# One body for both layers, and four whole copies of an expert in place of branches around its parts

## The chip, the cores and the metric

One core of one Trainium2 chip runs the whole program. The metric is the device time of one execution in microseconds (us), the median of three runs.

## The reference

One inference step of a transformer with DEPTH = 2 layers over 384 tokens (128 of context, 256 latent) of width 1024. Cut to what matters here:

```python
for l in range(DEPTH):                       # weights p of layer l
    # for the context tokens, and for the latent tokens with their own conditioning
    mod = silu(cond) @ p['w_ada'] + p['b_ada']
    sh1, sc1, g1, sh2, sc2, g2 = split(mod, 6)
    h = rms_norm(x, norm1) * (1 + sc1) + sh1
    q, k, v, u, gates = split(h @ p['w_in'])         # windowed attention and a convolution module
    mix = (sigmoid(g_a) * attention(q, k, v) @ w_attn_proj
           + sigmoid(g_c) * conv_module(u) @ w_conv_proj) @ w_out
    x = x + g1 * mix
    h = rms_norm(x, norm2) * (1 + sc2) + sh2
    x = x + g2 * moe(h)     # 16 experts of 1024 x 512, group-limited, top 2 for each token
y = rms_norm(x, final_norm)
```

All of it is float32. The expert weights are 3 x 2 MB for each of 16 experts in each layer.

## The kernel before

The program is written engine by engine: five instruction streams, one each for PE (TensorE, matmuls), ACT (ScalarE), DVE (VectorE), POOL (GpSimd) and SP (issues the weight transfers). They are kept in step by semaphores that only count up, so each wait names the count that it waits for. Such counts are written with helpers like `use(stage, i, l)`, which returns a PSUM bank `b` and the count `l * PER[b] + (INIT[b] + n)`.

A layer runs in this order. First the modulation (`ada_group`, `mod_cols`) beside the first norm. Then the input projection (`qkv`, L728, and the split products of `u`, L763 to L765). Then attention in twelve units, with the gate products (L742) and more `ada` groups put between them as fillers, while DVE works through the convolution's taps (L1588). Then the output projections, the second norm and the router. DVE finds each token's two experts in a chain of small steps (L1710 to L1742), each of which waits for the one before it through the semaphore `chain`; PE sorts the tokens by expert (L926). Last come the 16 experts and the addition to `xT` (L1852).

All five streams loop over the layers with Python's `for l in range(DEPTH)`: the code of a layer is written out twice, and `l` is a constant in each.

The expert stage of PE is written out for experts 0 and 1; a hardware loop (`pe.Fori(1, NE // 2)`) with two experts in its body, an even and an odd one, does the other fourteen. The weights stand in a ring of six 1 MB slots for even experts and six tiles `odd` for odd ones. An expert whose rows are 64 or fewer is "small" (narrow): its products use half of the array's columns twice (L603) and its down product 64 columns (L635, 128x64). A wide one uses L606. Each engine learns the width at run time from the table `narrow_e` (`width_of`) and branches (`either`). For one expert PE does:

```python
products(0, 2, small)      # gate product, 32 matmuls in the trace if narrow, 16 if wide
sums_of_before(0)          # rows of the expert before go back to their tokens, L659
products(1, 3, small)      # up product
sums_of_before(1)
turn_own(); turn_hid(small)    # transposes, L614 and L621
sums_of_before(2)
down(small)                # down product, L635, 16 matmuls
```

The sums depend on the width of the expert before: 2 matmuls each if it was narrow, 4 if it was wide. Before: a branch on the expert's own width around all of this, and inside it a branch on the width before at each of the three sums. `down` waits in lines 625 to 631 for the copy `hidT` (ACT, L1085) to be there, for its two PSUM banks and for the weights. SP issues the next weights as soon as a slot's last reader is done.

Of the kernel before, what the change touches and what calls it, by code (L numbers as in the profile page):

```python
# [27 lines left out]
DEPTH = 2  # L28
# [102 lines left out]
def build(nc, A):  # L131
    USES, INIT, MOE_AT, PER = bank_table()
    ctx = ExitStack()
    with ctx:
# [140 lines left out]
        narrow_e = sb("narrow_e", [1, NE], I32)  # L275
# [101 lines left out]
        def trail(b, l, e, last=False):  # L377
            return l * PER[b] + ((INIT[b] + MOE_AT[b] + 2 * NE - 1) if last else e * 2 + (INIT[b] + MOE_AT[b] + 2))

        def width_of(eng, e):  # L380

            return eng.value_load(narrow_e[0:1, bass.ds(e, 1)], min_val=0, max_val=1)

        def either(eng, narrow, step):

            with eng.If(narrow > 0):
                step(True)
            with eng.Else():
                step(False)
            eng.nop()  # L390

        def by_width(eng, e, step):

            either(eng, width_of(eng, e), step)

        w_ada = A["w_ada"].rearrange("l (c k p) n -> l c p k n", c=2, p=P)
        w_in = A["w_in"].rearrange("l (k p) n -> l p k n", p=P)
# [36 lines left out]
        def _(sp):  # L434
# [22 lines left out]
                src = A["x_prompt"][0] if t == 0 else A["x_sample"][0, (t - 1) * P:t * P, :]  # L457
                sp.dma_start(nat[:, t, :], src).then_inc(x_in, 16)

            for l in range(DEPTH):  # L460
                for c in range(NCHUNKS):
                    s = c % SLOTS
                    if c < SLOTS:
# [106 lines left out]
        def _(pe):  # L570
# [9 lines left out]
            for i in range(6):  # L580
                b, n = init_use("x", i)
                begin(b, n)
                t, h = i // 2, i % 2
# [84 lines left out]
                pe.wait_ge(sq_sum, q + 1)  # L668
                pe.matmul(ps[:, b, 0:T], ones[:], rstd[:], start=True, stop=True).then_inc(full[b], 1)

            for l in range(DEPTH):

                b, n = use("params", 0, l)
                begin(b, n)
# [243 lines left out]
                for half_at in range(2):  # L918
                    for k in range(KD):
                        b, n = use("spread", half_at * KD + k, l)  # L920
                        begin(b, n)
                        for i in range(2 * NT):
                            t, part = i // 2, (nat_hi, nat_lo)[i % 2]
# [13 lines left out]
                def expert(e, pair, odd_one, before_e=None):  # L937
                    alone = before_e is None
                    if odd_one:
                        tiles, landed_s, land_at = odd, landed_odd, l * (16 * NE // 2) + (pair * 16 + 16)  # L940
                    else:
                        tiles, landed_s, land_at = ring, landed, l * (16 * SLOT_USES) + (pair * 16 + 16 * (NCHUNKS // SLOTS + 1))
                    products, turn_own, turn_hid, down = expert_parts(
                        lambda b: expert_use(b, l, e), lambda b: lead(b, l, e, alone), freed, full, tiles, landed_s, land_at,
                        half, own_r, l * NE + (e + 2), xg_r, l * (NE + 1) + (e + 2))

                    def sums(t, small):
                        if not alone:
                            back(t, lambda b: expert_use(b, l, before_e), lambda b: trail(b, l, before_e), freed, full, small)

                    width = width_of(pe, e)
                    width_before = None if alone else width_of(pe, before_e)

                    def sums_of_before(t):
                        if not alone:
                            either(pe, width_before, lambda small_before: sums(t, small_before))

                    def whole(small):
                        products(0, 2, small)
                        sums_of_before(0)  # L960
                        products(1, 3, small)
                        sums_of_before(1)
                        turn_own()
                        turn_hid(small)
                        sums_of_before(2)
                        down(small)

                    either(pe, width, whole)

                def last_sums(small):  # L970
                    for t in range(NT):
# [35 lines left out]
                for i in range(6):  # L1007
                    b, n = use("y", i, l)
                    begin(b, n)
                    t, h = i // 2, i % 2  # L1010
# [15 lines left out]
            for i in range(6):  # L1026
                b = i % 3
                pe.wait_ge(freed[b], DEPTH * PER[b] + INIT[b] + i // 3)
                t, h = i // 2, i % 2
# [6 lines left out]
        def _(act):  # L1036
# [57 lines left out]
                    a, z = (64 * h, 64 * h + 64) if small else (0, P)  # L1094
                    act.activation(orow_hi[a:z, 512 * h:512 * h + 512], ps[a:z, 5 + h, :], ACT.Copy).then_inc(hi_s, 1)  # L1095

            for l in range(DEPTH):
                act.dma_start(cache_v[:], A["cache_v"][0, bass.ds(l, 1)].rearrange("o t h d -> (o t) (h d)")).then_inc(cache_in, 16)
                act.dma_start(cache_k[:], A["cache_k"][0, bass.ds(l, 1)].rearrange("o t h d -> (o t) (h d)")).then_inc(cache_in, 16)

# [16 lines left out]
                for i in range(9):  # L1117
                    b, n = use("qkv", i, l)
                    act.wait_ge(full[b], n + 1)
                    c, t = i // 3, i % 3  # L1120
# [215 lines left out]
        @block.gpsimd  # L1336
        def _(pool):
            pool.memset(ident[:], 0.0).then_inc(chain_p, 1)
            pool.memset(ones[:], 1.0).then_inc(consts, 1)
            pool.memset(before[:], 1.0).then_inc(chain_p, 1)  # L1340
            pool.memset(sel[:], 0.0).then_inc(chain_p, 1)
            pool.memset(mask[:], 0.0).then_inc(chain_p, 1)
            pool.wait_ge(chain_p, 4)
            pool.affine_select(out=ident[:], in_=ident[:], compare_op=ALU.not_equal, fill=1.0, base=0,
                               pattern=[[-1, P]], channel_multiplier=1).then_inc(consts, 1)

            pool.affine_select(out=before[:], in_=before[:], compare_op=ALU.is_gt, fill=0.0, base=0,
                               pattern=[[1, P]], channel_multiplier=-1).then_inc(consts, 1)

            pool.affine_select(out=mask[:, 0, 0:TL], in_=mask[:, 0, 0:TL], compare_op=ALU.is_ge, fill=NEG, base=P,  # L1350
                               pattern=[[-1, TL]], channel_multiplier=1).then_inc(consts2, 1)
            pool.affine_select(out=mask[:, 1, 0:TL], in_=mask[:, 1, 0:TL], compare_op=ALU.is_ge, fill=NEG, base=0,
                               pattern=[[1, TL]], channel_multiplier=-1).then_inc(consts2, 1)

            for j in range(4):
                pool.affine_select(out=sel[:], in_=sel[:], compare_op=ALU.not_equal, fill=1.0, base=-32 * j,
                                   pattern=[[-1, 2]], channel_multiplier=1).then_inc(chain_p, 1)
                pool.wait_ge(chain_p, 5 + j)
            pool.iota(down_i[:], pattern=[[0, NT], [-1, NE]], base=NE, channel_multiplier=0,
                      allow_small_or_imprecise_dtypes=True).then_inc(consts2, 1)  # L1360
            pool.iota(down_g[:], pattern=[[0, NT], [-1, NG]], base=NG, channel_multiplier=0,
                      allow_small_or_imprecise_dtypes=True).then_inc(consts2, 1)
            pool.memset(zero16[:], 0.0).then_inc(consts2, 1)

            for l in range(DEPTH):

                pool.wait_ge(k_pre, l + 1)
                pool.dma_start(A["new_k"][0, bass.ds(l, 1)].rearrange("o t h d -> (o t) (h d)"), qkv[:, 0, 512:640]).then_inc(kv_out, 16)
                pool.dma_start(A["new_v"][0, bass.ds(l, 1)].rearrange("o t h d -> (o t) (h d)"), qkv[:, 0, 640:768]).then_inc(kv_out, 16)


                pool.wait_ge(h_r, l * (2 * KD) + 2 * KD)
                settle(pool)
                pool.iota(count768, pattern=[[1, ROWS]], base=0, channel_multiplier=0,
                          allow_small_or_imprecise_dtypes=True).then_inc(counts_r, 1)
                pool.iota(count64.rearrange("p (u n) -> p u n", u=2), pattern=[[0, 2], [1, P // 2]], base=0, channel_multiplier=0,
                          allow_small_or_imprecise_dtypes=True).then_inc(counts_r, 1)
                pool.memset(sortedT[:, :, ROWS:PLACES], 0.0).then_inc(ends_zero, 1)
            pool.wait_ge(kv_out, 32 * DEPTH)
# [3 lines left out]
        def _(dve):  # L1383
# [95 lines left out]
                    dve.scalar_tensor_tensor(sums, ps[:, b, :], weight[:, t, bass.ds(at, 1)], sums,  # L1479
                                             ALU.mult, ALU.add).then_inc(fr[b], 1)  # L1480

            for l in range(DEPTH):
                steps[0] = 0

                def link(ins):
                    steps[0] += 1
                    ins.then_inc(chain, 1)
# [414 lines left out]
```

## Time and profile before

| | |
|---|---|
| median of 3 runs | 1285.12 us (1284.44 to 1289.71) |
| the profiled execution's own time | 1285.12 us |
| its span | 1283.4 us |
| PE busy | 1167.6 us (91%), 6178 matmuls |
| DVE, ACT busy | 700.7 us (55%), 431.0 us (34%) |
| moved by DMA | 305.23 MB, mean 238 GB/s |

The span runs from the first to the last recorded instruction. Register instructions, branches and waits don't count as busy. "Idle before" a group names what ended the wait ahead of it, and "issue" stands where the profile shows nothing that was waited for. A weight load (PEld) goes ahead of each matmul. A float32 matmul of the program is two passes, that is two matmuls and two weight loads of the trace; the transposes and the fp32r sums are one.

### The profile page before, as it was taken

The numbers are of one execution on the slowest core, as the hardware profiler recorded it, in microseconds if no ns is written. First come the engines' busy times: TensorE is split into PE (matmuls) and PEld (weight loads), VectorE is DVE, ScalarE is ACT, GpSimd is POOL, SyncE is SP. The second block draws the span as 40 slices with busy tenths as digits, with TensorE's granted clock in tenths as the row PEclk, the third lists the DMA queues.
The fourth block names the chain that finished last, engine by engine and source line by source line (L and its number), as shares of the span: only waits on it lengthen the run. The fifth ranks groups of instructions, "written<-read, shape, count | busy, mean of one in ns | idle before, by whom it ended". The sixth has DMA issues, their size and how long they took to land.

```text
span 1283.4 us, 18479 instructions
## 1 busy us (share of the span) xinstructions
PE 1167.6 (91%) x6178; PEld 764.3 (60%) x6179; DVE 700.7 (55%) x1425; ACT 431.0 (34%) x769; POOL 9.7 (1%) x30
## 2 busy tenths in 40 slices
PE   5999999999589999999799999999966999999983
PEld 2797555679374455555469755557946455455543
DVE  4464877674642245454656378867556154245455
ACT  2424545442332122222252355435333122122224
POOL 1000000000000000000000000000000000000000
PEclk8899999999789999999789999999987999999996
DMA  8742654535328889999783255552530899989931
GB/s 312 243 135 90 230 176 168 189 101 188 113 85 343 313 319 423 422 422 422 269 293 104 98 197 197 197 197 79 186 137 32 286 408 421 365 318 423 422 141 49
DMA packets 101966, 305.23 MB, mean 238 GB/s; under 512 B 7136, under 2 KB 47824, under 8 KB 77328
## 3 DMA queue, kind: packets, MB, share of 16 engines
q1 hardware_dynamic: 99248, 301.62, 62.9%
q10 hardware_dynamic: 2528, 2.50, 0.6%
q8 instruction: 41, 0.67, 0.2%
q0 software_dynamic: 128, 0.26, 0.1%
q14 instruction: 21, 0.17, 0.0%
HBM read 302.53 MB, written 1.84 MB: 237 GB/s over the span
## 4 chain that ended last, share of the span: by engine, by line
PE 82%; DVE 9%; ACT 4%; issue 3%; DMA 2%; SPq 0%; DVEq 0%; ACTq 0%
PE ps L742 15%; PE ps L603 15%; PE ps L635 10%; PE ps L728 5%; PE ps L606 5%; PE ps L659 5%; PE ps L763 4%; PE ps L764 4%; PE ps L765 3%; PE ps L926 3%; PE ps L689 3%; PE ps L833 2%; PE ps L701 2%; PE ps L808 1%; PE ps L878 1%
## 5 line engine op out<-in xcount | busy, mean ns | idle before, releaser
L742 PE MATMUL ps<-hT,ring 128*128 128x384 f32 x512 | 173.7, 493 | 0.0
L1479 DVE SCALAR_TENSOR_TENSOR nat<-ps,qT,nat 128x512 f32<-128x512 f32 x192 | 132.8, 745 | 47.2 <-PE ps L659 46.4
L1588 DVE SCALAR_TENSOR_TENSOR conv<-ub,dw,conv 128x414 f32<-128x414 f32 x240 | 136.5, 642 | 0.0
L742 PEld LDWEIGHTS ps<-hT,ring 128*128 128x128 f32 x512 | 95.5, 192 | 66.5 <-issue 7.3
L603 PE MATMUL ps<-ring,xgT 128*64 128x256 f32 x896 | 104.1, 385 | 2.0 <-issue 2.0
L603 PE MATMUL ps<-odd,xgT 128*64 128x256 f32 x832 | 95.2, 381 | 0.0
L603 PEld LDWEIGHTS ps<-ring,xgT 128*64 128x64 f32 x896 | 68.9, 138 | 39.1 <-issue 14.5
L603 PEld LDWEIGHTS ps<-odd,xgT 128*64 128x64 f32 x832 | 63.1, 137 | 34.0 <-issue 11.8
L1471 DVE TENSOR_TENSOR orow_hi<-ps,orow_hi 64x512 fp32r<-64x512 f32 x54 | 37.2, 689 | 84.2 <-ACT orow_hi L1095 83.3
L1460 DVE TENSOR_TENSOR hid<-silu,ps 128x256 f32<-128x256 f32 (+1 forms) x32 | 14.8, 463 | 125.0 <-PE ps L603 62.8
L659 PE MATMUL ps<-orow_hi,ownT 128*128 128x512 f32 x192 | 73.5, 467 | 7.2 <-DVE orow_hi L1471 4.5
L1085 ACT ACTIVATE hidT<-ps 128x256 f32<-128x256 f32 (+1 forms) x32 | 13.4, 418 | 181.6 <-PE ps L621 181.6
L635 PE MATMUL ps<-odd,hidT 128*64 128x512 f32 (+1 forms) x256 | 68.8, 597 | 4.3 <-ACT hidT L1085 4.1
L728 PE MATMUL ps<-ring,hT 128*128 128x256 f32 x288 | 67.0, 397 | 3.2 <-DVE hT L1435 3.2
L635 PE MATMUL ps<-ring,hidT 128*64 128x512 f32 (+1 forms) x256 | 65.4, 597 | 4.6 <-ACT hidT L1085 4.3
L1095 ACT ACTIVATE orow_hi<-ps 64x512 fp32r<-64x512 f32 (+1 forms) x64 | 37.9, 593 | 92.5 <-PE ps L635 91.9
L728 PEld LDWEIGHTS ps<-ring,hT 128*128 128x128 f32 x288 | 57.6, 201 | 11.9 <-issue 3.3
L689 PE MATMUL ps<-ring,condT 128*32 128x512 f32 x384 | 50.6, 647 | 4.1 <-DMA ring<-in_w_ada 4.1
L659 PEld LDWEIGHTS ps<-orow_hi,ownT 128*128 128x128 f32 x192 | 30.4, 194 | 35.3 <-issue 30.0
L635 PEld LDWEIGHTS ps<-odd,hidT 128*64 128x64 f32 (+1 forms) x256 | 25.1, 146 | 41.0 <-issue 39.9
L1082 ACT ACTIVATE silu<-ps 128x256 f32<-128x256 f32 (+1 forms) x32 | 13.4, 418 | 103.9 <-PE ps L603 68.1
L763 PE MATMUL ps<-merged_hi,w_hi 128*128 128x384 f32 x128 | 43.6, 341 | 4.8 <-DVE merged_lo L1666 4.8
(260 smaller groups left out, 1908.5 us busy)
## 6 DMA issues: line engine op xcount, KB each, us to landing
ring<-in_w_ada SPq DMA_DIRECT2D x48, 1024.0 KB, 8.1
odd<-in_w_e_up SPq DMA_DIRECT2D x32, 1024.0 KB, 11.1
ring<-in_w_e_gate SPq DMA_DIRECT2D x32, 1024.0 KB, 10.1
odd<-in_w_e_gate SPq DMA_DIRECT2D x32, 1024.0 KB, 10.7
ring<-in_w_e_up SPq DMA_DIRECT2D x32, 1024.0 KB, 10.6
ring<-in_w_e_down SPq DMA_DIRECT2D x32, 1024.0 KB, 9.3
odd<-in_w_e_down SPq DMA_DIRECT2D x32, 1024.0 KB, 10.3
ring<-in_w_in SPq DMA_DIRECT2D x30, 1024.0 KB, 5.5
```

The lines of the kernel that those rows point to most:

```text
L603: last = pe.matmul(ps[64 * hh:64 * hh + 64, b, 0:256], xgT[:, k, 0:64], tiles[s][:, o + hh * 256:o + (hh + 1) * 256], start=(k == 0), stop ...
L606: last = pe.matmul(ps[:, b, :], xgT[:, k, :], tiles[s][:, o:o + DE], start=(k == 0), stop=(k == KD - 1))
L635: last = pe.matmul(ps[a:z, 5 + h, :], rows, w, start=(k == 0), stop=(k == KE - 1))
L659: last = pe.matmul(ps[:, b, :], ownT[:, t * P:(t + 1) * P], rows[:, 512 * h:512 * h + 512], start=rows is parts[0], stop=rows is parts[-1])
L689: last = pe.matmul(ps[32 * k:32 * k + 32, b, :], condT[:, 4 * cc + k, :], ring[c % SLOTS][:, k * 512:(k + 1) * 512], start=(cc == 0), stop ...
L728: last = pe.matmul(ps[:, b, 0:256], hT[:, k, t * P:(t + 1) * P], ring[q % SLOTS][:, k * 256:(k + 1) * 256], start=(k == 0), stop=(k == KD ...
L742: last = pe.matmul(ps[:, b, 0:T], ring[c % SLOTS][:, o:o + P], rhs(k), start=(k == 0), stop=(k == k_tiles - 1))
L763: pe.matmul(ps[:, b, 0:T], upper, hi[:, k, 0:T], start=(k == 0), stop=False)
L764: pe.matmul(ps[:, b, 0:T], upper, lo[:, k, 0:T], start=False, stop=False)
L765: last = pe.matmul(ps[:, b, 0:T], lower[:, o:o + P], hi[:, k, 0:T], start=False, stop=(k == k_tiles - 1))
L1479: dve.scalar_tensor_tensor(sums, ps[:, b, :], weight[:, t, bass.ds(at, 1)], sums, ALU.mult, ALU.add).then_inc(fr[b], 1)
L1588: dve.scalar_tensor_tensor(conv[:, i, :], src, w, conv[:, i, :], ALU.mult, ALU.add).then_inc(tapped, 1)
```

## The change

The five layer loops become hardware loops: one body, and `l` is a value in a register. On PE the three branches around the sums go; in their place a branch on the width before is put directly inside the branch on the own width, ahead of all work, so that each of the four pairs of widths has a whole copy of the expert's instructions. `by_width` is now one function that loads the width and branches.

```diff
-        def width_of(eng, e):
-            return eng.value_load(narrow_e[0:1, bass.ds(e, 1)], min_val=0, max_val=1)
-        def either(eng, narrow, step):
+        def by_width(eng, e, step):
+            narrow = eng.value_load(narrow_e[0:1, bass.ds(e, 1)], min_val=0, max_val=1)
             with eng.If(narrow > 0):
                 step(True)
             with eng.Else():
                 step(False)
             eng.nop()
-        def by_width(eng, e, step):
-            either(eng, width_of(eng, e), step)
...
-            for l in range(DEPTH):
+            with sp.Fori(0, DEPTH) as l:
...
-            for l in range(DEPTH):
+            with pe.Fori(0, DEPTH) as l:
...
-                    width = width_of(pe, e)
-                    width_before = None if alone else width_of(pe, before_e)
-
-                    def sums_of_before(t):
-                        if not alone:
-                            either(pe, width_before, lambda small_before: sums(t, small_before))
-
-                    def whole(small):
+                    def whole(small, small_before):
                         products(0, 2, small)
-                        sums_of_before(0)
+                        sums(0, small_before)
                         products(1, 3, small)
-                        sums_of_before(1)
+                        sums(1, small_before)
                         turn_own()
                         turn_hid(small)
-                        sums_of_before(2)
+                        sums(2, small_before)
                         down(small)
 
-                    either(pe, width, whole)
+                    if alone:
+                        by_width(pe, e, lambda small: whole(small, None))
+                    else:
+                        by_width(pe, e, lambda small: by_width(pe, before_e, lambda small_before: whole(small, small_before)))
...
-            for l in range(DEPTH):
+            with act.Fori(0, DEPTH) as l:
...
-            for l in range(DEPTH):
+            with pool.Fori(0, DEPTH) as l:
...
-            for l in range(DEPTH):
-                steps[0] = 0
-
+            with dve.Fori(0, DEPTH) as l:
```

## Rows read from the trace of the kernel before

**Rows 1.** The page's chain of waits: shares of the span by engine.

```profile
PE 82%; DVE 9%; ACT 4%; issue 3%; DMA 2%; SPq 0%; DVEq 0%; ACTq 0%
```

**Rows 2.** Busy time by stretch: from:to, length, engines (xinstructions), clock, DMA share, GB/s.

```profile
0.00:376.00 376.00, 335.56 (x1667) 243.88 (x1669) 236.25 (x500) 152.74 (x276) 6.80 (x25) 0.94 0.49 166
113.00:257.00 144.00, 143.87 (x698) 83.13 (x699) 109.87 (x230) 74.44 (x148) 0.00 (x0) 1.00 0.51 176
320.00:376.00 56.00, 37.57 (x184) 29.18 (x183) 35.69 (x110) 20.55 (x36) 1.87 (x3) 0.79 0.20 71
460.00:620.00 160.00, 156.72 (x1089) 91.72 (x1087) 78.70 (x143) 39.55 (x70) 0.00 (x0) 1.00 1.01 413
620.00:653.00 33.00, 23.79 (x140) 13.17 (x136) 23.13 (x55) 8.94 (x17) 0.00 (x0) 0.78 0.74 258
```

**Rows 3.** DMA queues from 0 to 376 us: packets, MB, share of 16 engines.

```profile
q8 instruction: 13, 0.21, 0.2%
```

**Rows 4.** Waits of PE by line: us in total, times, longest us.

```profile
PE ps L606 <- issue: 4.6, 2, 2.6
PE ps L603 <- issue: 2.0, 1, 2.0
```

**Rows 5.** Timeline of PE, 426 to 435 us: start, us, line, idle before.

```profile
427.17 3.65 PE L635 MATMUL ps<-ring,hidT 128*64 128x512 f32 x16
433.39 1.84 PE L606 MATMUL ps<-odd,xgT 128*128 128x512 f32 x2 [2.57 <-issue]
```

**Rows 6.** DMA queues from 428.9 to 433.3 us.

```profile
q8 instruction: 1, 0.02, 1.4%
```

**Rows 7.** Timeline of all engines at the border between the layers.

```profile
631.17 6.29 DVE L1852 SCALAR_TENSOR_TENSOR xT<-ps,mod,xT 128x128 f32<-128x128 f32 x24 [1.87 <-PE ps L1018]
...
638.47 3.42 ACT L1057 ACTIVATE mix<-xT 128x384 f32<-128x384 f32 x8 [15.80 <-issue]
...
653.66 33.92 PE L728 MATMUL ps<-ring,hT 128*128 128x256 f32 x144 [1.87 <-DVE hT L1435]
```

**Rows 8.** Timeline of experts 0 and 1 of layer 0, outside the expert loop.

```profile
388.40 0.38 ACT L1085 ACTIVATE hidT<-ps 128x256 f32<-128x256 f32 x1 [4.08 <-PE ps L621]
...
388.83 3.65 PE L635 MATMUL ps<-ring,hidT 128*64 128x512 f32 x16 [0.47 <-ACT hidT L1085]
...
408.52 0.60 ACT L1085 ACTIVATE hidT<-ps 128x512 f32<-128x512 f32 x1 [8.24 <-PE ps L621]
...
409.17 7.13 PE L635 MATMUL ps<-odd,hidT 128*128 128x512 f32 x16 [0.31 <-ACT hidT L1085]
```

**Rows 9.** Timeline of a narrow expert inside the expert loop.

```profile
487.05 3.65 PE L603 MATMUL ps<-ring,xgT 128*64 128x256 f32 x32
...
490.63 0.73 PE L659 MATMUL ps<-orow_hi,ownT 128*128 128x512 f32 x2
...
491.30 3.67 PE L603 MATMUL ps<-ring,xgT 128*64 128x256 f32 x32
...
496.29 0.38 ACT L1085 ACTIVATE hidT<-ps 128x256 f32<-128x256 f32 x1 [5.09 <-PE ps L621]
...
497.05 3.65 PE L635 MATMUL ps<-ring,hidT 128*64 128x512 f32 x16 [0.33 <-ACT hidT L1085]
...
500.51 3.65 PE L603 MATMUL ps<-odd,xgT 128*64 128x256 f32 x32
```

**Rows 10.** Timeline of DVE in the routing: two chained steps.

```profile
347.65 0.21 DVE L1725 TENSOR_TENSOR rb<-ra,r 128x48 f32<-128x48 f32 x1
347.89 0.21 DVE L1726 TENSOR_TENSOR rb<-rb,down_i 128x48 f32<-128x48 f32 x1
```

**Rows 11.** Chain in order of time: gate products of the wide experts.

```profile
392.49 7.06 PE ps L606 x16
...
433.39 8.83 PE ps L606 x16
...
992.66 8.81 PE ps L606 x16
1085.81 7.06 PE ps L606 x16
...
1109.94 6.87 PE ps L606 x16
```

**Rows 12.** DMA queues from 450 to 620 us.

```profile
q1 hardware_dynamic: 10129, 68.27, 98.4%
q14 instruction: 1, 0.01, 0.0%
```

## The prediction

> **What bounds the kernel now.** I read the page's chain of waits first. TensorE (PE) carries 82% of it, VectorE and ScalarE 13%, and 3% is "issue", time in which an engine waited for nothing that the profile shows [rows 1]. So a change pays or costs where it touches PE, or the serial stretches in which PE waits. The table by stretches says where those are [rows 2]: in the attention stretch PE is busy 143.87 of 144 us, in the expert loop 156.72 of 160, at the full clock in both. Around the routing (320 to 376) it is busy 37.57 of 56, and at the border between the layers (620 to 653) 23.79 of 33. There VectorE and ScalarE set the pace, and the reader is to see that every added delay counts there. DMA is at its ceiling in the expert loop (413 GB/s, share 1.01), yet no row of PE's waits there names a DMA.
>
> The diff computes nothing new. It changes how the program is laid out and what the sequencers do between the instructions of the five engines. So the views that matter are the instruction queues and the gaps between instructions.
>
> **Part 1: one body for both layers.** The five layer loops become hardware loops. Three things follow.
>
> *Fetching.* PE's instructions come over queue q8, 16 KB to a packet. In the first 376 us it moved 13 packets [rows 3] while PE shows 1667 matmuls and 1669 weight loads [rows 2], so one packet holds some 257 of these records. Fetching runs along with the work and hides: in the attention stretch PE has no gap. The border is another matter. Now the second layer's code follows the first's in order; after the change each engine jumps back over its whole layer, some 13 packets and more for PE, and must fetch where it lands. In the expert stage PE has three gaps without a releaser: 2.0 us at the stage's start in either layer, and one of 2.57 us [rows 4]. The last is a long jump. PE's last matmuls of expert 2 begin at 427.17 and last 3.65 us; the first of expert 3 begins at 433.39, after 2.57 us with no releaser [rows 5], and inside that gap q8 moves one packet [rows 6]. The jump there goes over the narrow half of the odd expert. So a missed jump costs between 2.57 us (what showed) and 6.22 us (433.39 less 427.17, if all the time behind the matmuls was the jump's). At the border the chain is: last xT update of VectorE ends at 637.46, ScalarE's squares begin at 638.47, PE's 144 matmuls of qkv at 653.66 [rows 7]. ScalarE and VectorE both jump after that last update, and nothing else runs to cover them. I take the middle, 4.4 us, once (there is one back edge in two layers). Bounds 0 (if the jump were already fetched) and 6.2.
>
> *Waits.* Every wait value of the form l*PER+... was a constant and is now worked out in a register. For PE the trace shows both kinds at one place, the handoff from ScalarE's hidT copy to PE's down product. In the experts outside the loop the copy ends at 388.78 and 409.12 and PE starts at 388.83 and 409.17, 0.05 us later [rows 8]. Inside the expert loop, where the values depend on e, it ends at 496.67 and PE starts at 497.05, 0.38 us later [rows 9]. Four waits lie there (line 625 to 631), so a register value costs a tenth of a microsecond or less, where its wait ends last. VectorE's chained steps run at one per 0.24 us with 0.21 us of work each [rows 10]; the register step behind each can run while that one executes, so I put these at nothing, with that execution as cover. The taps of the convolution last longer still and PE covers them. Left are handoffs between engines with two or more waits, in the serial stretches: I take 25 a layer at 0.1 us, 2 x 2.5 = 5 us. In the expert stage each value gains the term in l; I take 0.1 us for each of 30 experts, 3 us. Bounds 0, and 0.33 us in both (50 x 0.33 + 30 x 0.33 = 26 us).
>
> *Transfers.* SP's issues get register addresses and its own jump back. The ring loads of a layer's first chunks are issued from 612 on and used from 638 on, so a delay of up to 6 us is covered. The same holds for POOL, which only waits.
>
> **Part 2: four whole copies of an expert.** Per expert PE now takes one branch on e's width and three on the width of the expert before. After the change it takes two, and each of the four pairs has its own full copy.
>
> What goes: two branches an expert. Does one show? A narrow expert runs 487.05 to 500.51, 13.46 us [rows 9]. Behind the down product lie two value loads, a branch and half the time the loop's back edge; the 16 matmuls take 500.51 - 497.05 = 3.46 us, and the first product follows without a gap. So PE's queue hides a branch. The sums do cost something at their edges (491.30 - 490.63 = 0.67 us for two matmuls, of which a 128x512 matmul in the down product takes 0.22), 0.1 to 0.24 us at each of four edges; the branch and the change of instruction form fall together there. The form stays, and since the head's branch hides, I put this gain at nothing. If it were all the branches', the gain would be 4 x 0.2 x 30 = 24 us.
>
> What comes: length. A narrow half has 85 matmuls in the trace's counting (32 + 32 + 16 + 5), a wide half 55, and the sums of an expert 6 or 12. The two experts of the loop body have 2 x (85 + 18 + 55 + 18) = 352 matmuls now and 2 x (91 + 97 + 61 + 67) = 632 after, that is 704 and 1264 records, 2.7 and 4.9 packets, with register instructions on top. Now the longest jump passes 103 matmuls (0.8 packet); after, leaving the first copy passes 225 (1.75 packets), reaching a wide copy 188 (1.5). The packet next in order no longer contains the target, so nearly each first visit should stall. Which first visits occur follows from the widths [rows 11]: in layer 0 experts 1 and 3 are wide, in layer 1 experts 0, 6 and 7. I count expert 1, the odd head after 2, and 3 in layer 0; the loop head, the odd head, the loop's tail and 6 in layer 1: seven, one of which exists today. Expert 7 comes behind a wide one whose down product lasts 7 us and covers it. Six more at the 2.57 us that showed gives 15.4 us; at 6.2 us each, 37. Below: 0, if what is one packet further on is fetched in time. I take the low price since a narrow down product (3.65 us) stands before each, as in the row.
>
> After its first visit a copy should stay. Today's body of 2.7 packets and more goes round without a single packet on q8 from 450 to 620 [rows 12].
> The Trainium skill has a rule that speaks against this change (Runtime: NRT & Kernel Launch, instruction fetch mechanics): "A taken branch whose target isn't in the current 2-page window forces a DMA fetch". By two pages of 16 KB today's loop would already fetch in each round, and the trace disagrees: none on q8. The same section gives PE more room than the others, 128 KiB; by that 4.9 packets stay too.
>
> **Sum.** 1285.1 (the profiled execution, which is also the median; its span is 1283.4) + 4.4 + 5 + 3 + 15.4 - 0 = 1312.9, so 1313 us.
>
> **Rivals.**
> 1. *The longer body does not stay.* Some or all packets are fetched again in each round. For it: 4.9 packets plus register instructions is beyond anything the trace shows as kept. Against: nothing is fetched today at 2.7. From 30 experts, at 2.57 us each 77 us, at 6.2 us 186 us: 1375 to 1485. Chance 0.09. It is also what the skill's two-page rule would do here.
> 2. *The stalls are few.* The fetch runs far enough ahead, or two of the seven share a packet, and register waits hide: +0 to +6 us, 1285 to 1291. For it: long stretches without a gap, and in layer 1 today no such stall at all [rows 4]. Chance 0.10.
> 3. *The removed branches were the gap at the sums* (the other side). Up to 24 us of gain at the edges L603 to L659 and back, against 13 to 28 us of cost; it decides from about 0.7 us an expert with the costs at half of what I take: 1285 - 24 + 14 = 1275. Against it is the head without a gap. Chance 0.07.
> The forecast, stalls at first visits with a delayed border and slower handoffs, has 0.74.
>
> **How the numbers follow.** The likeliest case goes from 1291 to 1345: its low end is half the stalls and little else, its high end 37 + 6 + 15. A range of 1289 to 1345 leaves out rivals 1 and 3 and a part of 2. A measurement of this kernel tells a change from none at about 0.5% (6.4 us). Slower is the forecast (nearly all of it), rival 1 and a little of 2: 0.83. Same is most of rival 2 and a margin of the forecast: 0.10. Faster is rival 3: 0.07.
>
> **What would show it.** Gaps on PE without a releaser of 2.5 to 6 us at experts 1 and 3 of layer 0 and 2 to 4 and 6 of layer 1, and none in the last eight experts of a layer; q8 in the expert loop quiet after those (rival 1: packets in every round). From the last xT update to PE's first qkv matmul, now 16.2 us, some 20. A steady narrow expert, now 13.46 us, at 13.5 to 13.6 (rival 3: under 13). The copy of hidT to the down product at 0.4 to 0.5 us. Wrong I would be by the number of stalls and their price, the largest term and read from a single gap.

## The result, and the profile after

The change makes the kernel slower: 1328.99 us median (1322.96 to 1335.97, 4 runs) against 1284.78 for the kernel before (1283.81 to 1289.71), ratio 1.0338 with a 95% interval of 1.0275 to 1.0401. The forecast was 1313 us in a range of 1289 to 1345. The profiled execution of the kernel after took 1332.29 us, its span is 1330.7 us, and its TensorE clock was granted at 0.938 in the mean (0.948 before).

The page after, engines and instruction queue q8 (columns: busy us, share of the span, instructions; then packets, MB, share of 16 engines; q8 moved 41 packets before):

```profile
PE 1176.6 (88%) x6178; PEld 764.8 (57%) x6179; DVE 701.7 (53%) x1425; ACT 433.7 (33%) x771; POOL 9.7 (1%) x30
...
q8 instruction: 52, 0.85, 0.3%
...
PE 80%; DVE 7%; issue 6%; ACT 4%; DMA 1%; ACTq 0%; DVEq 0%; SPq 0%
```

The work is the same: 6178 matmuls on either side. The chain's share of "issue" doubled, 3% to 6% [rows 1]. Two engines show a little more busy time: ACT has two instructions more, and PE 9.0 us more with the same matmuls. Both come back below.

First the stretches, since a total says nothing of place (columns as in [rows 2]; the windows are moved to the same work where the program runs later):

```profile
113.00:257.00 144.00, 142.71 (x692) 82.33 (x693) 107.34 (x228) 72.96 (x149) 0.00 (x0) 0.99 0.53 181
320.00:376.00 56.00, 37.10 (x182) 28.58 (x182) 36.60 (x113) 19.64 (x34) 1.86 (x3) 0.79 0.23 79
...
381.00:441.00 60.00, 53.17 (x242) 27.07 (x243) 13.87 (x25) 10.52 (x17) 0.00 (x0) 0.91 0.82 308
...
460.00:641.00 181.00, 176.30 (x1147) 100.62 (x1145) 84.15 (x151) 43.49 (x77) 0.00 (x0) 1.00 0.98 399
```

Attention and routing stand as before [rows 2], and so does the expert loop from 460 on: PE is busy 97% of it at the full clock. What is left is the first third of the expert stage and the border. From the starts and ends of the matmuls, the whole execution divides like this (us):

| | start to first qkv | to first expert product | expert stage | last down to last xT | xT to qkv | to first expert product | expert stage | tail |
|---|---|---|---|---|---|---|---|---|
| before | 41.0 | 337.5 | 242.9 | 16.0 | 16.2 | 339.0 | 250.3 | 40.5 |
| after | 41.8 | 339.4 | 259.6 | 15.7 | 21.0 | 338.7 | 273.8 | 40.7 |

The two expert stages cost 16.7 and 23.5 us, 40.2 together, and the border 4.8. The first two columns are no evidence: over the runs of this study they vary by several us, also between kernels whose code is the same there.

The chain of waits of the kernel after, in order of time, shows where the 40 us lie:

```profile
391.79 3.65 PE ps L628 x16
395.44 5.29 issue
400.73 9.48 PE ps L599 x16
...
438.01 3.58 PE ps L628 x16
441.60 10.34 issue
451.94 9.47 PE ps L599 x16
...
1055.92 3.39 issue
1059.31 3.67 PE ps L596 x32
...
1072.96 6.37 issue
1079.33 6.33 PE ps L596 x32
...
1095.63 7.06 issue
1102.69 6.59 PE ps L596 x32
...
1129.04 3.65 PE ps L628 x16
1132.69 7.08 PE ps L599 x16
```

L628 is the down product (L635 before), L599 and L596 the wide and the narrow gate product (L606 and L603). There are five gaps, each between an expert's last matmul and the next one's first, and only where a copy runs for the first time in its layer: expert 1 (395), expert 3 (441), then in layer 1 experts 2, 3 and 4. They add up to 5.29 + 10.34 + 3.39 + 6.37 + 7.06 = 32.45 us, against the single 2.57 before [rows 5]. Expert 6 of layer 1, wide for the first time inside the loop, has none (1132.69).

Second, see what follows a gap. An undisturbed wide gate product takes 7.06 us [rows 11], here 9.48 and 9.47; a narrow one takes 3.65 [rows 9], here 6.33 and 6.59. The granted clock says why (window right after the second gap):

```profile
451.94:461.40 9.46, 9.46 (x17) 4.23 (x18) 0.00 (x0) 0.00 (x0) 0.00 (x0) 0.75 0.22 69
```

PE is busy all the time and has a mean clock of 0.75, between its two levels of 1.2 and 2.4 GHz, after having stood still for 10.34 us; further on it is 1.00 again. While the two slowed narrow products run it is 0.57 and 0.55. Summed over the five first products: 2.4 + 2.4 + 0.1 + 2.7 + 3.0, less the 1.8 us that the old gap cost in the same way (8.83 against 7.06, [rows 11]), is 8.8 us. That is PE's 9.0 us of added busy time. Gaps and clock together: 29.9 + 8.8 = 38.7 of the 40.2 us.

Inside the longest gap the instruction queue q8 moves three packets. In the gaps of 5.29, 6.37 and 7.06 us it moves two each; the one of 3.39 us has none inside, the last packet came 1.4 us before it. From 475 to 640 us, with every copy of layer 0 visited that the widths ask for, none of q8. First the longest gap, then that stretch:

```profile
q8 instruction: 3, 0.05, 1.7%
```

```profile
q1 hardware_dynamic: 10255, 67.67, 99.9%
q14 instruction: 2, 0.02, 0.0%
```

The border after (timeline; [rows 7] before), and under it queue q14 from 656 to 661 us:

```profile
652.82 3.70 DVE L1839 SCALAR_TENSOR_TENSOR xT<-ps,mod,xT 128x128 f32<-128x128 f32 x14
...
660.57 1.28 ACT L1046 ACT_TABLE_LOAD   x1 [18.51 <-issue]
661.86 3.42 ACT L1046 ACTIVATE mix<-xT 128x384 f32<-128x384 f32 x8
...
677.49 2.96 PE L721 MATMUL ps<-ring,hT 128*128 128x256 f32 x8 [1.37 <-DVE hT L1424]
```

```profile
q14 instruction: 3, 0.02, 1.6%
```

The last xT update ends at 656.52. ScalarE's squares begin at 661.86, 5.34 us later; before it was 638.47 - 637.46 = 1.01. Of this delay 1.28 us is a table load that was not there, the first instruction of the new loop body: it is one of ACT's two added instructions (the other is the same load at 16.93 us, where the body begins for layer 0). The rest is a late start, 4.05 us behind the xT update. q14 moves three packets here; in the same place before it moves none.

Last the steady narrow expert, and the handoff of hidT in it (timeline):

```profile
492.87 3.62 PE L596 MATMUL ps<-odd,xgT 128*64 128x256 f32 x32
...
502.09 0.38 ACT L1074 ACTIVATE hidT<-ps 128x256 f32<-128x256 f32 x1 [5.05 <-PE ps L614]
...
502.82 3.65 PE L628 MATMUL ps<-odd,hidT 128*64 128x512 f32 x16 [0.34 <-ACT hidT L1074]
506.27 3.65 PE L596 MATMUL ps<-ring,xgT 128*64 128x256 f32 x32
```

506.27 - 492.87 = 13.40 us, 13.46 before [rows 9]; from hidT's end (502.47) to the down product 0.35, 0.38 before. These are single experts; most narrow ones behind a narrow one take 13.41 us before and 13.43 after, with 0.33 and 0.34 us at the handoff. Taken together, the registers in the wait values and the removed branches change nothing here. That each does nothing does not follow, and the two halves below show otherwise.

### The profile page after: what moved, and what is told of

Same layout as the page of the kernel before. It is cut to its first block, busy times and chain, and to the rows that moved or that the text cites. A ratio compares the mean times of both kernels' runs of the same rounds, so it can differ in the third digit from the quotient of the medians.

```text
span 1330.7 us, 20238 instructions
## 1 busy us (share of the span) xinstructions
PE 1176.6 (88%) x6178; PEld 764.8 (57%) x6179; DVE 701.7 (53%) x1425; ACT 433.7 (33%) x771; POOL 9.7 (1%) x30
## 4 chain that ended last, share of the span: by engine, by line
PE 80%; DVE 7%; issue 6%; ACT 4%; DMA 1%; ACTq 0%; DVEq 0%; SPq 0%
PE ps L596 15%; PE ps L735 14%; PE ps L628 10%; PE ps L599 6%; PE ps L721 5%; PE ps L652 4%; PE ps L756 3%; PE ps L757 3%; PE ps L758 3%; PE ps L919 3%; PE ps L682 3%; PE ps L694 2%; PE ps L826 2%; PE ps L801 1%; PE ps L871 1%
## 5 line engine op out<-in xcount | busy, mean ns | idle before, releaser
L596 PE MATMUL ps<-ring,xgT 128*64 128x256 f32 x896 | 107.1, 393 | 12.5 <-issue 12.5
L596 PE MATMUL ps<-odd,xgT 128*64 128x256 f32 x832 | 97.9, 388 | 6.4 <-issue 6.4
L596 PEld LDWEIGHTS ps<-ring,xgT 128*64 128x64 f32 x896 | 68.5, 141 | 53.3 <-issue 29.0
L596 PEld LDWEIGHTS ps<-odd,xgT 128*64 128x64 f32 x832 | 64.1, 140 | 42.3 <-issue 20.7
L628 PE MATMUL ps<-odd,hidT 128*64 128x512 f32 (+1 forms) x256 | 68.8, 597 | 5.1 <-ACT hidT L1074 5.0
L628 PE MATMUL ps<-ring,hidT 128*64 128x512 f32 (+1 forms) x256 | 65.4, 597 | 5.7 <-ACT hidT L1074 5.7
L599 PE MATMUL ps<-odd,xgT 128*128 128x512 f32 x96 | 47.1, 648 | 15.6 <-issue 15.6
L628 PEld LDWEIGHTS ps<-odd,hidT 128*64 128x64 f32 (+1 forms) x256 | 25.1, 146 | 41.8 <-issue 40.7
```

The costliest lines, as they stand in the source:

```text
L596: last = pe.matmul(ps[64 * hh:64 * hh + 64, b, 0:256], xgT[:, k, 0:64], tiles[s][:, o + hh * 256:o + (hh + 1) * 256], start=(k == 0), stop ...
L599: last = pe.matmul(ps[:, b, :], xgT[:, k, :], tiles[s][:, o:o + DE], start=(k == 0), stop=(k == KD - 1))
L628: last = pe.matmul(ps[a:z, 5 + h, :], rows, w, start=(k == 0), stop=(k == KE - 1))
```

## The experiments

Each is compared with the kernel before on the same chip (1283.5 to 1284.4 us), with its interval. In the diffs "after" or "before" is the kernel that was edited.

### The two halves of the change

**copies**: after, with the layers written out again.

```diff
-            with pe.Fori(0, DEPTH) as l:      # the same for sp, act, pool, dve
+            for l in range(DEPTH):
```

> The four whole copies alone; the layers stay written out twice. Theory A (PE stalls while it fetches code at the first visit to each copy, and then runs at the lower clock for a while): most of the loss is here. The expert stages took 40 us longer in the trace of the changed kernel, so I expect 1285 + 30 to 45, about 1323 us, with gaps of 3 to 10 us without a releaser at some four to six expert starts and none after each copy's first visit. Theory B (the layer loops and their register waits cost it): 1285 to 1293 us.

**loops**: before, with `Fori(0, DEPTH)` on all five engines and nothing else.

> The layer loops alone; the branches around the sums stay. Theory A: the border between the layers costs 4.4 us as in the changed kernel, the waits 2 to 3 us, and the short copies still stall once or twice: 1289 to 1298 us, about 1292. Theory B: 1315 to 1330 us.

Measured: copies 1315.53 us, ratio 1.0260 [1.0238, 1.0281]; loops 1298.45, ratio 1.0114 [1.0097, 1.0132]. The excesses of 31 and 14 us add up to 45.5, the change has 44.2: the two halves nearly add. The waits of PE for nothing, first in copies, then in loops (total us, times, longest):

```profile
PE ps L596 <- issue: 20.6, 4, 9.4
PE ps L599 <- issue: 16.8, 3, 10.5
```

```profile
PE ps L606 <- issue: 7.9, 3, 3.1
PE ps L603 <- issue: 3.0, 2, 2.0
```

With copies the five gaps are there (4.26, 10.48, 2.78, 9.36, 6.51), and the border is as it was, 16.2 us. With loops one gap comes to expert 1 of layer 0 (3.09 us) and the border is 20.96. Loops lies just past the upper end of what was expected of it; that gap is one piece that the sum for it lacked.

The steady narrow expert of copies (timelines of PE and ScalarE) shows what the kernel after hides:

```profile
484.24 3.62 PE L596 MATMUL ps<-odd,xgT 128*64 128x256 f32 x32
...
493.45 0.38 ACT L1074 ACTIVATE hidT<-ps 128x256 f32<-128x256 f32 x1 [5.08 <-PE ps L614]
...
493.89 3.65 PE L628 MATMUL ps<-odd,hidT 128*64 128x512 f32 x16
497.38 3.62 PE L596 MATMUL ps<-ring,xgT 128*64 128x256 f32 x32
```

The expert takes 13.14 us and the down product starts 0.05 us behind hidT. The usual values of the four kernels, for narrow experts behind narrow ones:

| | branches at the sums | `l` in the wait values | narrow expert | hidT to down product |
|---|---|---|---|---|
| before | yes | no | 13.41 | 0.33 |
| copies | no | no | 13.13 | 0.05 |
| loops | yes | yes | 13.43 | 0.34 |
| after | no | yes | 13.43 | 0.34 |

All of these experts stand in the expert loop, so their wait values depend on e as well. With that alone the handoff is 0.05 us. Either the branches or the layer term on top make it 0.33, and both together make it no longer. Expert 1 of layer 0 stands outside the loop, with no e in its values, and fits: 0.05 us with the branches alone (before), 0.05 with the layer term alone (after), 0.33 with both (loops). So of these three things (branches, e, `l`) one alone costs nothing and two together show. Why is not settled here. The removed branches are worth 0.28 us an expert in copies, some 7 us in the 25 experts whose handoff shortens (an estimate from these rows), and in the kernel after the layer term in the waits takes the same amount back. The sums of PE's waits for hidT at the down product agree: 8.4 us before, 2.1 in copies, 10.7 after. Where no sums stand ahead of the down product to cover it, the layer term shows alone: expert 0 of layer 0 has a handoff of 0.05 us before and 0.33 after.

**loops_pe** and **loops_ad**: before, with the hardware loop on PE alone, and on ScalarE and VectorE alone.

> Only PE's layer loop; the other four engines keep their layers written out. If the border's delay comes from ScalarE and VectorE (my step in the prediction), the span from the last xT update to PE's first qkv matmul stays within 2 us of 16.2 us and the time is 1285 to 1291. If PE's own jump back sets it, that span is about 20 us and the time 1289 to 1294.

> Only the layer loops of ScalarE and VectorE. If the border's delay comes from these two: last xT update to first qkv matmul about 20 us, time about 1290. If from PE: 16 to 17 us and 1285 to 1287. Register waits of these two engines in the rest of a layer: no more than 1 us a layer by what the changed kernel's trace shows between the first qkv matmul and the first expert (339 us in both).

Measured: loops_pe 1294.22 us, ratio 1.0071 [1.0052, 1.0089]; loops_ad 1289.84, ratio 1.0047 [1.0028, 1.0067]. The squares and the first qkv at the border, in loops_pe and then in loops_ad:

```profile
649.88 3.41 ACT L1057 ACTIVATE mix<-xT 128x384 f32<-128x384 f32 x8 [15.63 <-DVE xT L1852]
...
665.91 24.40 PE L728 MATMUL ps<-ring,hT 128*128 128x256 f32 x100 [1.64 <-DVE hT L1435]
```

```profile
641.72 1.28 ACT L1057 ACT_TABLE_LOAD   x1 [18.73 <-issue]
643.02 3.41 ACT L1057 ACTIVATE mix<-xT 128x384 f32<-128x384 f32 x8
...
658.71 31.49 PE L728 MATMUL ps<-ring,hT 128*128 128x256 f32 x137 [1.37 <-DVE hT L1435]
```

From the last update of xT (648.86 and 637.79) to qkv: 17.05 us with PE's loop, 20.92 with the other two, 16.2 before. So the border's cost is that of ScalarE's and VectorE's loops, where nothing covers it; PE's own loop costs 0.8 us there, beside their work. Which of the two engines has the larger part these runs do not tell, apart from ScalarE's table load. The total of loops_pe was above what was expected: its expert stages cost 6 and 2 us with a gap of 3.44 at expert 1 of layer 0. That is the same first-visit gap as in loops, so it belongs to PE's code and not to the border.

### Is it length or the nested branches?

**dead**: before, with a third, whole copy of the expert behind a condition that is never met, in both halves of each expert but the first. `dead` makes the same products, transposes and down product, with the sums of a narrow expert before.

```diff
                         down(small)
+                        if not alone:
+                            with pe.If(width > 1):
+                                dead(small)
+                            pe.nop()
...
```

> The kernel before, with its three branches around the sums, plus one copy of the narrow and one of the wide expert that is never run, placed behind each live one under a branch on a width above 1. The loop body has about as much code as the changed kernel's. Theory A (code to be jumped over is what costs): gaps without a releaser at first visits and 1300 to 1325 us though nothing more is executed than one untaken branch an expert. Rival (what costs is how the branches are nested and taken, not the length of code between them): 1285 to 1290 us.

Measured: 1325.27 us (1324.18 to 1328.83), ratio 1.0335 [1.0308, 1.0362]. PE's waits:

```profile
PE ps L603 <- issue: 24.9, 4, 8.8
PE ps L606 <- issue: 17.0, 3, 10.7
```

Gaps of 4.25, 10.74, 8.81, 8.82 and 5.26 us, at the same five places as after the change. Here the three branches at the sums are kept, the nesting by pairs of widths is absent, and the layers are written out; what is added is one branch an expert and instructions that never run, between those that do. The branch by itself costs nothing that shows: the steady narrow expert stays at 13.41 us. The code costs 41.8 us, nearly as much as the whole change, and in the expert stages alone 44.7 us. This is the clearest finding: what costs is code that lies between the instructions that run, although it never runs. Whether a gap follows the distance of a single jump or how much of the body is not yet there, these kernels don't separate, as both grew together.

### Does a longer body stay?

**over**: after, with two more whole copies of the narrow expert behind each expert of the loop, never run. Each expert also takes one value load and one branch more.

```diff
+                            never = pe.value_load(narrow_e[0:1, bass.ds(e, 1)], min_val=0, max_val=3)
+                            with pe.If(never > 1):
+                                whole(True, True)
+                                whole(True, True)
+                            pe.nop()
...
```

> The changed kernel plus two more narrow copies behind each expert of the loop that are never run. The body grows from 5.8 to 8.9 packets of 256 instructions. If PE keeps eight packets, as the copies' stalls at first visits only and the silence after them suggest for 5.8, some packets are fetched again in every round: at least one stall of 3 to 7 us in each of 14 rounds on top, 1400 us or more. If it keeps more than nine, only the jumps at first visits grow: 1325 to 1345.

Measured: 1719.3 us (2 runs), ratio 1.3396 [1.3356, 1.3437]. The chain of waits in the middle of the expert loop, and queue q8 from 475 to 800 us:

```profile
594.08 17.13 issue
611.21 5.09 PE ps L596 x32
...
626.27 11.13 issue
637.40 2.82 PE ps L596 x11
```

```profile
q8 instruction: 60, 0.98, 1.5%
```

Now nearly every expert in the loop is preceded by a wait, most of them of 10 to 18 us, the extremes being 4.1 and 22.1. Counted in the instructions of the program, at 256 to a packet, the loop's body on PE is 3.4 packets before, 5.8 after, some 6.0 in dead and 8.9 here. Up to 6.0 nothing is fetched again (dead, too, moves no packet of q8 from 475 to 640 us). At 8.9 the 60 packets come in some 11 experts, 11 packets a round, so everything is. The limit lies between, and the first rival would have been right for a body half as long again, though at a higher price than its 2.57 to 6.2 us an expert. These sizes of the body in packets are my count of the program; the traces show only the matmuls and weight loads among them. The Trainium skill gives PE's instruction memory as 128 KiB, 2048 instructions in blocks of 256 (Runtime: NRT & Kernel Launch, Instruction fetch mechanics); these four kernels agree with it, and not with that section's window of two pages.

### Does the place decide?

**slot** and **slot_far**: before, with the loop's head put at instruction slot 65, or 190, of its block of 256.

```diff
-                with pe.Fori(1, NE // 2) as i:
+                with nc.Fori(1, NE // 2, engines=[pe.engine], head_slot={pe.engine: 65}) as i:
```

> The kernel before with the expert loop's first instruction placed at slot 65 of a fetch block in both layers, so that the odd expert's wide half no longer starts in the packet after the next. Theory A: the one gap of 2.57 us before expert 3 of layer 0 goes, and with it the 1.8 us by which its first product ran slower than later ones: 1281 to 1283 us. Rival (that gap has another cause): 1285.

> The kernel before with the expert loop's first instruction at slot 190 of a fetch block in both layers. By the program's own counting the loop of layer 1, which shows no gap, starts near there, that of layer 0 near slot 55. Theory A with placement: the gap before expert 3 of layer 0 goes, none comes in layer 1: 1279 to 1282 us. If which visit stalls depends on more than the loop's place (the pattern of widths, what was fetched ahead of the loop), gaps of 1.5 to 5 us stay or appear elsewhere: 1284 to 1295.

Measured: slot 1294.19 us, ratio 1.0081 [1.0061, 1.0100]; slot_far 1284.86, ratio 1.0008 [0.9988, 1.0028]. Timeline of PE in layer 1 of slot:

```profile
1040.73 6.00 PE L603 MATMUL ps<-ring,xgT 128*64 128x256 f32 x32 [4.41 <-issue]
...
1058.17 2.16 PE L603 MATMUL ps<-odd,xgT 128*64 128x256 f32 x18 [1.48 <-issue]
```

No instruction of the work differs from before, yet layer 1 has two gaps that it did not have. In layer 0 the wait before expert 3 falls to 1.09 us, but one of 2.37 us comes in the middle of its gate product, after 9 of 16 matmuls, where the code has no branch. So a stall comes at a place in the code, and not only at a branch. The product behind layer 1's first gap takes 6.00 us where 3.65 is normal, the clock again. With slot 190 layer 1 has none and layer 0's gap stays at 2.79, although it was expected to go. So the place decides some stalls, by up to 10 us, but I could not say beforehand which.

### Can hints to the fetch take it away?

**hint**: after, with a prefetch hint for the jump back of the layer loops. **hint_odd**: before, with the hint for the odd expert's branch set at the start of the even one. **hint_out**: after, with the four copies ending in one common place and a hint, at each copy's start, for the jump to it.

```diff
# hint
-            with pe.Fori(0, DEPTH) as l:      # the same for sp, act, dve
+            with nc.Fori(0, DEPTH, engines=[pe.engine], hint_back_edge=True) as l:
# hint_odd
+                    at = pe.mark_branch_hint_location()
                     expert(i * 2, i, False, i * 2 - 1)
-                    expert(i * 2 + 1, i, True, i * 2)
+                    expert(i * 2 + 1, i, True, i * 2, at)   # its branch on the width gets branch_hint(at)
...
# hint_out, in each copy
+                        mark = eng.mark_branch_hint_location()
                         step(a == 1, b == 1)
+                        eng.br(end).branch_hint(mark)
```

> The changed kernel with a prefetch hint for the layer loops' jump back, on PE, ScalarE, VectorE and SP. If the border's 4.4 us is the fetch of the jump's target and the hint brings it in time, last xT update to first qkv matmul falls from 20.8 to about 16.5 us and the time by 4 us against the changed kernel (1329), to about 1325. If the hint is spent or dropped on the way (the inner loops and branches lie between it and the jump), nothing changes: 1323 to 1336.

> The kernel before with one prefetch hint in each layer's expert loop: at the top of the even expert it names the branch to the odd expert's wide half. Theory A: the gap of 2.57 us before expert 3 of layer 0 goes and its products run at full speed (another 1.8 us): 1284 falls to 1279 to 1281. If a hint spoils the fetch of the packet next in order, new gaps appear where the branch isn't taken: 1284 to 1300. Rival (gap not from the fetch): 1284.

> The changed kernel with the same nested branches, but one common end for the four copies of an expert and at each copy's start a prefetch hint for the jump to that end. The jumps into a copy stay without a hint. Theory A: of the changed kernel's gaps, those after a copy that is left over two or three others go (before experts 2, 3 and 4 of layer 1: 3.4, 6.4 and 7.1 us, and half of the 10.3 us before expert 3 of layer 0), those on the way in stay (5.3 us before expert 1, the other half before expert 3): 1329 falls by 15 to 25 us to 1304 to 1314. If hints don't act in time, 1323 to 1336.

Measured: hint 1332.81 us, ratio 1.0373 [1.0346, 1.0400]; hint_odd 1284.49, ratio 1.0006 [0.9987, 1.0025]; hint_out 1345.73, ratio 1.0472 [1.0439, 1.0505]. The border in hint:

```profile
661.01 1.28 ACT L1046 ACT_TABLE_LOAD   x1 [16.85 <-DVE dw L1480]
...
676.88 13.48 PE L721 MATMUL ps<-ring,hT 128*128 128x256 f32 x48 [1.96 <-DVE hT L1424]
```

The last xT ends at 659.10 here, so xT to qkv is 17.78 us, 3.2 less than after the change. The table load starts 1.9 us after xT, not 4.05, and from 658.5 to 663.5 us q14 moves one packet, where it moved three at the border of the kernel after. Nothing but a hint to the fetch was added, so instructions that came late were 3.2 us of the border's 4.8. The whole does not get faster by it: 3.2 us is 0.25%, under what these runs can tell, and part of it goes again at the end. Behind the last down product hint takes 42.6 us, 1.9 more than after, with a gap of 2.28 us without a releaser that after doesn't have. The hints in the expert stage fail. In hint_odd the gap is still 2.94 us, and hint_out has seven gaps where after has five:

```profile
PE ps L619 <- issue: 22.7, 4, 9.8
PE ps L616 <- issue: 20.5, 5, 5.3
```

Its q8 moves 58 packets in all. Why a hint works over a whole layer and not within one or two experts these runs do not settle.

**after_again**: the kernel after once more, as the measure for the others.

> The changed kernel unchanged, beside the two others on the same chip: 1323 to 1336 us, the same five gaps in the expert stages, 32 us together within 4.

Measured: 1332.67 us, ratio 1.0376 [1.0347, 1.0405], gaps 5.42, 10.16, 3.69, 5.66 and 6.99: the places are fixed, the prices move by some tenths.

No version beat both kernels.

## Why the prediction was right or wrong

The main mechanism was right: stalls on first visits in the expert stage and a delayed border. That the steady rounds stand as they did was forecast too, nearly, but two of its terms cancel there that had been sized wrongly, and this was luck. The sum of 28 us fell short of the 44 measured, and its terms were off in both directions.

- **Removed branches at nothing: right for the whole, wrong for the step.** In copies they are worth 0.28 us an expert, some 7 us, all at the handoff of hidT (0.33 to 0.05 us). The prediction looked at the branch behind the down product, which PE's queue does hide, and took that for all of them. Rival 3's 24 us and its expert under 13 us are excluded, also by copies (13.13); a gain of its kind is real, and less than a third as large.
- **The border at 4.4 us: held in size (4.8), and two of its parts were not seen.** It was priced as a missed jump of PE's kind; PE's is 0.8 (loops_pe). The cost is ScalarE's and VectorE's (loops_ad), and 1.28 of it is a table load at the head of the body, which is no fetch. That the middle of two bounds came so near is luck.
- **Register waits at 5 + 3 us: wrong in both parts.** The 5 us of the serial stretches did not come: from qkv to the first expert product layer 1 takes 338.7 us, 339.0 before. In the expert stage they cost nothing beside the branches (loops) and some 7 us without them (after against copies), where 3 stood. The steady expert did not reach the 13.5 to 13.6 us forecast, nor its handoff 0.4 to 0.5. The step that failed read 0.38 against 0.05 us in two kinds of experts [rows 8, rows 9] as the price of a value that depends on e, and added a price for each further term. Copies has the same dependence on e and a handoff of 0.05: the 0.33 us comes only where the branches at the sums and the e in the values meet, and the layer term on top of both adds nothing.
- **The number of first-visit stalls: nearly.** Of the places named, expert 1 and expert 3 of layer 0 stalled, the latter by the order of the code holding two jumps (out of expert 2's copy, into expert 3's wide one) in one gap of 10.34 us, and in layer 1 the loop's head, the odd head and the loop's tail. Expert 6 of layer 1 was forecast to stall and didn't; in hint_out it does (5.52 us). Which first visit stalls depends on where the code lies (slot), and that was beyond the argument by distance.
- **The price of a stall at 2.57 us: wrong, the largest error.** The four single gaps average 5.5 us, the double one takes 10.34; 29.9 us more than before where 15.4 stood. The upper bound in the prediction, 6.22 us a jump, was nearer than the low one. The single row that set the price came from a jump of 0.8 packet, with one packet on q8 in its gap. The prediction itself worked out that the new jumps pass 1.5 to 1.75 packets, and still gave them the short jump's price; two packets come in each of three of the gaps and three in the longest.
- **A missing term: the clock after a gap, 8.8 us.** It stood in the rows (8.83 against 7.06 after today's gap, [rows 11]) and was not made a term of the sum.
- **"After its first visit a copy stays": held,** at 5.8 packets by the program's count. Over shows that rival 1 is real at 8.9.
- **Rival 2, few stalls,** is excluded by the five gaps.

With the terms as measured, in the profiled executions: 1285.1 + 4.8 (border) + 0 (registers and removed branches, which cancel) + 29.9 (gaps) + 8.8 (clock) = 1328.6, and the profiled execution took 1332.29. Of the rest of 3.7 us, 1.5 lies in the expert stages and some 2.7 in the first layer's part ahead of them, where it is not told from what runs differ by. Shown by experiment are that the two halves nearly add, that code which never runs is enough to bring the gaps, that branches and layer term cancel in the steady expert, and that the body's limit lies between 6.0 and 8.9 packets. That a gap's size follows from fetching is read from packets of q8 inside it, and not from a run in which the gap alone was removed.

## What to carry to other kernels

Code that is never run still has a price when branches pass over it: count the packets between a branch and its target at every first visit, and don't give a long jump the price that a short one showed. Write out copies only where they save more than that, and keep a loop's body within what stays. A branch can be hidden at one place and show at another: look at it where the next instruction waits for a handoff. And where a change does two things, a part of the time that stands still can be a gain and a loss that cancel; only the halves, run apart, tell. Where an engine stood still, add the slower clock of its next instructions to the price of the gap.

## What the hardware showed that was not expected

- A stall on a taken branch costs 3.4 to 7.1 us visible behind a narrow down product, and 10.3 us where two come together; the first product after it took 2.4 to 3.0 us more in four of the five cases, at a mean clock of 0.75 while a wide one ran and of 0.55 to 0.57 while a narrow one did.
- There is a cliff between 6.0 and 8.9 packets of body: from no fetch in a round to a wait of mostly 11 and 17 us in turn before each expert, 1.34 times the whole kernel's time.
- A mere shift of the loop's head, with no change to the work, cost 0.8%, and one stall moved into the middle of a product; this kernel's time may thus be uncertain by about that much under an edit of PE's code ahead of the loop (two places were tried).
- Behind the sums of a narrow expert the handoff of hidT to the down product takes 0.05 us with one of three things ahead of it (the branches at the sums, e in the wait values, `l` in them), 0.33 with any two and 0.34 with all three.
- A hardware loop's body on ScalarE begins with a table load of 1.28 us.
